# The transposes of the sample cache's compression as pairs of 64-row tiles

## The chip, the cores and the metric

The kernel runs on one core of one Trainium2 chip. The metric is the time of one execution on the device in microseconds (us); smaller is better. All data are float32. Engines are named as in the profile: PE is TensorE, PEld its weight load, DVE is VectorE, ACT is ScalarE, POOL is GpSimd, SP is SyncE.

## What is computed

One inference step through two layers, a convolution mixer and sparse attention, for a prompt of 512 tokens and for 8 sample sequences of 8 new tokens each with 2048 cached tokens. The change is in one part of the second layer: the compression of the cached keys and values of the samples. It doesn't need the first layer's output, so its work is laid beside the first layer's convolution.

```python
def compress(kseq, pe, w1, b1, w2):
    B, L = kseq.shape[:2]
    r = CMP_BLOCK // CMP_STRIDE                       # 32 // 16
    nchunk = L // CMP_STRIDE
    chunks = kseq[:, :nchunk * CMP_STRIDE].reshape(B, nchunk, CMP_STRIDE, N_KV, HEAD_DIM)
    w1r = w1.reshape(r, CMP_STRIDE, HEAD_DIM, CMP_HID)
    parts = jnp.einsum("bcsgd,jsdh->jbcgh", chunks, w1r)
    nc = nchunk - r + 1
    h = jnp.einsum("sd,sdh->h", pe, w1) + b1
    for j in range(r):
        h = h + parts[j][:, j:j + nc]
    return jnp.einsum("bcgh,hd->bcgd", jax.nn.silu(h), w2)
```

For each sample and for keys and values apart (16 units), the 2048 cached tokens are 128 chunks of 16 tokens, with 4 heads of 64 values. `parts` contracts over the token in the chunk and the value, so the data need these on the partitions, and the cache has the chunk there: each piece is transposed.

## The kernel before, in words

The program is written out by hand for each engine, with semaphores between them; each engine works its own list in order. Its first long stage is a loop over 16 tiles of 128 channels (`CT`), and in tile `ct` the unit `u = ct` of the compression is done as well. PE's list for a tile is: `product` (L1344, 16 products of 288 columns for the gate), `state_turn` (a few transposes), `turn(ct, 0)`, a second `product`, `latent` of the unit before (small products L1391 or L1396), then `turn(ct, 1)`, `hidden(ct, 0)`, `turn(ct, 2)`, `hidden(ct, 1)`, `turn(ct, 3)`, `hidden(ct, 2)`, `hidden(ct, 3)`. `STEPS` is 4, so there are 64 calls of `turn` and 64 of `hidden`.

A step `(u, k)` goes through three engines. ACT's `regroup` copies two token slots of the unit's cache rows into `rl`, two copies (L792) that raise `rl_ready`. PE's `turn` waits for that and for `xt_ev` (the two PSUM banks are free again), and transposes eight blocks of 128 chunks by 128 values (`rlf[:, g, h]`, head `g`, half `h`) with the identity as the moving operand, four into bank `TURN` and four into `TURN + 1` (banks 4 and 5); the last raises `turned_x`. ACT's `turned_out` copies the two banks into `xtr` (L784, twice, `xt_ev`), and PE's `hidden` multiplies them with the weights, eight products of 508 columns into bank 6 (L1367). PE does `turn(u, k + 1)` ahead of `hidden(u, k)`, so that ACT's copies have a block of products to lie beside. DVE computes the depthwise convolution of the prompt in the same stage (L1040), POOL that of the samples (L664 to L679). SP loads the weights (`load_weights`, L467) and the cache pages of a unit (`load_unit`, L480), each behind PE's or ACT's progress.

After the loop come 32 more blocks of `product` for the second gate, the normalisation, and the output product of the first layer (L1451), whose weights SP loads into `ring` behind `z_ps` and `st_sum`; then the attention layer. Its last part, over the samples, has in `step` both transposes of full tiles (L1640, L1675) and products over 8 new tokens only (L1654), of 8 rows.

Of the kernel before, what the change touches and what calls it, by code (L numbers as in the profile page):

```python
# [11 lines left out]
P = 128  # L12
# [13 lines left out]
NKV = 4  # L26
# [22 lines left out]
TURN, HID, MISC = 4, 6, 7  # L49
# [4 lines left out]
STEPS = 4  # L54
# [26 lines left out]
def build_program(nc, x_prompt, x_sample, state_conv, cache_kv, cache_win, page_table,  # L81
# [4 lines left out]
    with ctx:  # L86
        def sem(name):
            return ctx.enter_context(nc.semaphore(name))
# [3 lines left out]
        bank = [ctx.enter_context(nc.psum_tensor(f"bank{i}", [P, 512], F32)) for i in range(8)]  # L92

        def at(kib, n):

            o = int(kib * 256)
            assert o + n <= ARENA
            return arena[:, o:o + n]
# [6 lines left out]
        ident = at(54, P)  # L105
# [35 lines left out]
        rlf = at(13.5, 1024).rearrange("p (g h m) -> p g h m", g=NKV, h=2)  # L141
# [100 lines left out]
        xc_in = [sem(f"xc_in{c}") for c in range(XBUF)]  # L242
        rl_ready = sem("rl_ready")
        turned_x = sem("turned_x")
        xt_ev = sem("xt_ev")
        xt_used = sem("xt_used")
        h_silu = sem("h_silu")
# [1077 lines left out]
        def _(pe):  # L1325
# [22 lines left out]
            def turn(u, k):  # L1348
                pe.wait_ge(rl_ready, 2 * (u * STEPS + k + 1))
                if u or k:  # L1350
                    pe.wait_ge(xt_ev, 2 * (u * STEPS + k))
                for g in range(NKV):
                    for h in range(2):
                        col = (g % 2) * 256 + h * P
                        last = pe.transpose(bank[TURN + g // 2][:, col:col + P], rlf[:, g, h], ident)  # L1355
                last.then_inc(turned_x, 1)

            def hidden(u, k):
# [41 lines left out]
            for ct in range(CT):  # L1400
                if ct:
                    pe.wait_ge(gl_free, ct)
                product(2 * ct, GL, gl_ps)
                state_turn(ct)
                if ct:
                    turn(ct, 0)
                    pe.wait_ge(a_free, ct)
                product(2 * ct + 1, A, a_ps)
                if ct == 0:
                    turn(0, 0)  # L1410
                    pe.wait_ge(s_wc, 32)
                    pe.wait_ge(s_w2, 48)
                else:
                    latent(ct - 1)
                for k in range(1, STEPS):
                    turn(ct, k)
                    hidden(ct, k - 1)
                hidden(ct, STEPS - 1)
                if ct == 0:
                    pe.wait_ge(s_cbs, 2)  # L1420
                    pe.wait_ge(misc_ev, 1)
                    for s in range(2):
                        last = pe.matmul(bank[MISC][:, s:s + 1], cbs[:, s], ones[:, 0:1], start=True, stop=True)
                    last.then_inc(misc_ps, 1)
# [3 lines left out]
            for i in range(CT):  # L1428
# [5 lines left out]
                if i == 1:  # L1434
# [4 lines left out]
                    for h in range(2):  # L1439
                        pe.matmul(bank[4 + h][:, 0:HALF], ones, y_sum[:, h * HALF:(h + 1) * HALF], start=True, stop=True)  # L1440
                        last = pe.matmul(bank[6 + h][:, 0:HALF], ones, y_sq[:, h * HALF:(h + 1) * HALF], start=True, stop=True)
# [4 lines left out]
            for c in range(CT):  # L1446
                pe.wait_ge(yn_ready, c + 1)
                pe.wait_ge(ring_in[c % RING], 16 * (c // RING + 1))
                for t in range(TT):
                    r = ROWS[t]  # L1450
                    last = pe.matmul(bank[t][0:r, :], y[:, c, t * P:t * P + r], ring[:, c % RING], start=c == 0,  # L1451
                                     stop=c == CT - 1)
# [6 lines left out]
            for t in range(TT):  # L1459
                r = ROWS[t]  # L1460
                pe.wait_ge(o_free, t + 1)
                for c in range(CT):
                    last = pe.matmul(bank[t][0:r, :], y[:, c, t * P:t * P + r], wx[:, c], start=c == 0, stop=c == CT - 1)  # L1463
# [18 lines left out]
            with pe.Fori(0, 2) as it:  # L1482
                for k in range(KT):
                    pe.wait_ge(ring_in[k], it * 32 + 112)
                    for r in range(GRP):
# [3 lines left out]
                        for h in range(2):  # L1489
                            last = pe.matmul(bank[2 * r + h][:, 0:HALF], ring[:, k, r * P:(r + 1) * P],  # L1490
                                             xT[:, k, h * HALF:(h + 1) * HALF], start=k == 0, stop=k == KT - 1)
# [18 lines left out]
            for n in range(4):  # L1510
                for t in range(4):
                    col = (2 + 2 * (n // 2)) * 256 + (n % 2) * P
                    last = pe.transpose(bank[4 + n][:, t * P:(t + 1) * P], kvr[:, t, col:col + P], ident)
                last.then_inc(kt_ps, 1)
            for n in range(4):
                col = (2 + 2 * (n // 2)) * 256 + (n % 2) * P
                last = pe.transpose(bank[0][:, n * 64:(n + 1) * 64], kvr[0:64, 4, col:col + P], ident[0:64, 0:64])
            last.then_inc(kt_ps, 1)
            for m in range(8):
                last = pe.transpose(bank[1][:, m * 64:(m + 1) * 64], zr[0:64, 4, m * P:(m + 1) * P], ident[0:64, 0:64])  # L1520
# [6 lines left out]
            for n in range(4):  # L1527
                for k in range(4 * n, 4 * n + 4):
                    last = pe.transpose(bank[4 + n][:, (k % 4) * P:(k % 4 + 1) * P], rlp[k // 8][:, k % 8], ident)
                last.then_inc(xtp_ps, 1)  # L1530
            for k in range(16):
# [3 lines left out]
                h = bank[2 + s][:, 0:4 * PCN].rearrange("p (g n) -> p g n", g=4)  # L1535
                for j in range(2):
                    last = pe.matmul(h, wc[:, s, j, q], xtp[:, k, :, j:j + PCN], start=(q == 0 and j == 0),
                                     stop=(q == SP2 - 1 and j == 1))
# [4 lines left out]
            for g in range(2):  # L1543
                last = pe.matmul(bank[0][:, 0:2 * PCN].rearrange("p (a n) -> p a n", a=2), w2pad[:, g], hk[:, :, g],
                                 start=g == 0, stop=g == 1)
            last.then_inc(w2p_ps, 1)
            pe.wait_ge(hp_ev, 2)
            for g in range(NKV):
                last = pe.matmul(bank[1][0:PCN, g * HD:(g + 1) * HD], htp[:, 1, g * PCN:(g + 1) * PCN], w2v,
                                 start=True, stop=True)  # L1550
# [4 lines left out]
            for i in range(4):  # L1555
                for m in range(8):
                    last = pe.matmul(bank[i][:, m * 2 * PC:(m + 1) * 2 * PC], qT[:, m, i * P:(i + 1) * P],
                                     kctp[:, m // 4].rearrange("p g n -> p (g n)"), start=True, stop=True)
                last.then_inc(cs_ps, 1)
            pe.wait_ge(vbd_in, 64)  # L1560
            for i in range(4):
# [3 lines left out]
                for g in range(NKV):  # L1565
                    last = pe.transpose(bank[4 + i % 2][:, g * P:(g + 1) * P], pc[i % 2][:, g * P:(g + 1) * P], ident)
# [4 lines left out]
                for g in range(NKV):  # L1571
                    last = pe.matmul(bank[6 + g // 2][:, (g % 2) * 256:(g % 2 + 1) * 256], pcT[:, g * P:(g + 1) * P], vbd[:, g],
                                     start=True, stop=True)
# [4 lines left out]
            for gp in range(2):  # L1578
                with pe.Fori(0, 2) as it:
# [14 lines left out]
                    for u in range(33):  # L1594
                        if u + 2 < 32:
                            scores(u + 2)
                        if u < 32:
                            i = UNITS[u][1]
# [3 lines left out]
                            for k in range(i + 1):  # L1602
                                last = pe.transpose(bank[3 + u % 2][:, k * P:(k + 1) * P], prob[:, u % 3, k * P:(k + 1) * P], ident)  # L1603
                            last.then_inc(u_tp, 1)
                        if u >= 1:
                            v = u - 1
                            g2, i, br, c = UNITS[v]
# [3 lines left out]
                            col = (3 + 2 * br) * 256 + (gp * 2 + g2) * HD  # L1611
                            for k in range(i + 1):
                                last = pe.matmul(bank[5 + v % 3][:, 0:HD], probT[:, v % 2, k * P:(k + 1) * P], kvr[:, k, col:col + HD],  # L1613
                                                 start=k == 0, stop=k == i)
# [103 lines left out]
            for t in range(TT):  # L1718
                r = ROWS[t]
                for nh in range(2):  # L1720
# [4 lines left out]
                    for m in range(8):  # L1725
                        last = pe.matmul(bank[n % 8][0:r, :], oT[:, m, t * P:t * P + r], w_o[:, m, nh * 512:(nh + 1) * 512],  # L1726
                                         start=m == 0, stop=m == 7)
# [28 lines left out]
```

## Time and profile before

| | us |
|---|---|
| median of 3 runs | 1779.51 |
| the three runs | 1773.37, 1779.51, 1782.76 |
| the profiled execution, its own time | 1783.36 |
| its span in the profile | 1781.7 |
| mean granted clock of PE | 0.954 of full |
| busy PE / PEld / DVE / ACT / POOL | 1653.9 / 1069.0 / 888.9 / 489.6 / 467.3 |

Durations are those of one instruction from its start to its end. Instructions of PE overlap: the next starts before the one before has ended. So a group's mean duration is longer than the distance between two starts, and what a block of them takes is read from the start of the first to the start of what follows. In a timeline, a row gives the start of the first instruction of a group, the time from there to the end of its last, and their count. The rows are of the form `128*64 128x48`: rows times columns of the weights in the array, then the moving operand.

### The profile page before, as it was taken

Reading aid. Unit: us, or ns where it says so; the run is one execution under the profiler, and the core shown is the slowest. Engines: PE = TensorE matmul, PEld = TensorE weight load, DVE = VectorE, ACT = ScalarE, POOL = GpSimd, SP = SyncE. Lnnn points to the kernel's source line nnn. Section 1 sums busy time; section 2 is a strip of 40 time slices with the busy share of each in tenths; the row PEclk is TensorE's granted clock in tenths of the full one; section 3 lists DMA queues with packets and bytes.
Section 4 is the critical chain, followed back from the end, with each engine's and each line's share of the span. In section 5 each row is a group of like instructions: output and inputs, shape, how many; then the busy total and the mean of one; then the engine's idle time right before and its main releaser. Section 6 shows DMA issues by size and latency. Waiting matters only on the chain.

```text
span 1781.7 us, 24118 instructions
## 1 busy us (share of the span) xinstructions
PE 1653.9 (93%) x7005; PEld 1069.0 (60%) x7005; DVE 888.9 (50%) x1829; ACT 489.6 (27%) x1069; POOL 467.3 (26%) x520
## 2 busy tenths in 40 slices
PE   3999999999999999399989999998998979999897
PEld 3666666666666677233433375376777857777753
DVE  0678878887887760001320000017777754454334
ACT  1434334333433222100000000023666632323100
POOL 2656556646655521100000000002000023333100
PEclk9999999999999999799989999978999989999789
DMA  6553333333331424511002263103000045554511
GB/s 170 137 132 96 96 91 103 98 100 91 98 96 38 132 71 153 229 55 47 0 18 59 57 164 65 27 3 99 1 1 2 1 150 180 173 188 130 129 36 41
DMA packets 181431, 158.38 MB, mean 89 GB/s; under 512 B 52422, under 2 KB 164425, under 8 KB 181129
## 3 DMA queue, kind: packets, MB, share of 16 engines
q1 hardware_dynamic: 170518, 133.56, 26.0%
q0 software_dynamic: 6144, 16.79, 3.0%
q10 hardware_dynamic: 4664, 6.83, 1.3%
q8 instruction: 43, 0.70, 0.2%
q14 instruction: 62, 0.51, 0.1%
HBM read 150.31 MB, written 16.38 MB: 94 GB/s over the span
## 4 chain that ended last, share of the span: by engine, by line
PE 89%; DVE 2%; issue 2%; another core or an unknown queue 2%; ACTq 2%; ACT 2%; DMA 0%; POOLq 0%; SPq 0%; POOL 0%; DVEq 0%
PE bank L1344 21%; PE bank L1367 13%; PE bank L391 11%; PE bank L1654 5%; PE bank L1451 4%; PE bank L1589 4%; PE bank L1726 4%; PE bank L1463 4%; PE bank L1613 4%; PE bank L1490 3%; PE bank L1355 3%; PE bank L1698 3%; PE bank L1603 2%; PE bank L1675 2%
## 5 line engine op out<-in xcount | busy, mean ns | idle before, releaser
L1040 DVE SCALAR_TENSOR_TENSOR arena<-arena 128x512 f32<-128x512 f32 x464 | 424.6, 989 | 0.0
L1344 PE MATMUL bank<-arena 128*128 128x288 f32 x1536 | 380.0, 407 | 0.9 <-DVE arena L1007 0.9
L1344 PEld LDWEIGHTS bank<-arena 128*128 128x128 f32 x1536 | 291.3, 191 | 86.2 <-issue 8.3
L1367 PE MATMUL bank<-arena 128*128 128x508 f32 x512 | 239.6, 614 | 0.0
L391 PE MATMUL bank<-arena 128*128 128x512 f32 (+3 forms) x480 | 203.5, 571 | 2.7 <-DVE arena L1095 1.1
L1367 PEld LDWEIGHTS bank<-arena 128*128 128x128 f32 x512 | 93.2, 190 | 109.7 <-issue 109.7
L391 PEld LDWEIGHTS bank<-arena 128*128 128x128 f32 (+1 forms) x480 | 80.0, 193 | 125.9 <-issue 121.3
L434 DVE SCALAR_TENSOR_TENSOR arena<-arena,bank 128x512 f32<-128x512 f32 (+1 forms) x20 | 13.6, 682 | 262.0 <-PE bank L1451 176.6
L664 POOL TENSOR_TENSOR arena<-arena 128x248 f32<-128x248 f32 x128 | 134.0, 1081 | 1.3
L705 POOL MEMSET arena<- 128x1024 f32 x1 | 1.0, 951 | 467.5 <-ACT arena L922 467.5
L1654 PE MATMUL bank<-arena 128*128 128x64 f32 (+2 forms) x736 | 101.9, 295 | 3.3 <-DMA arena<-in_cache_kv_dram 3.3
L1451 PE MATMUL bank<-arena 128*128 128x512 f32 (+1 forms) x160 | 76.6, 624 | 30.6 <-DMA arena<-in_conv_w_out_dram 30.6
L1654 PEld LDWEIGHTS bank<-arena 128*128 128x128 f32 (+2 forms) x736 | 98.0, 212 | 6.9 <-issue 5.4
L1589 PE MATMUL bank<-arena 128*128 128x128 f32 (+3 forms) x256 | 99.5, 477 | 1.6 <-DVE arena L1154 1.6
L671 POOL TENSOR_TENSOR arena<-arena 128x1024 f32<-128x1024 f32 (+1 forms) x64 | 97.3, 1520 | 5.0
L784 ACT COPY arena<-bank 128x512 f32<-128x512 f32 x128 | 68.8, 589 | 106.3 <-PE bank L1355 88.9
L753 POOL DMA_DIRECT2D arena<-in_cache_kv_dram x128 | 71.0, 555 | 97.0 <-issue 97.0
L1613 PE MATMUL bank<-arena 128*128 128x64 f32 x640 | 87.1, 269 | 0.0
L1613 PEld LDWEIGHTS bank<-arena 128*128 128x128 f32 x640 | 82.9, 195 | 2.3 <-issue 0.2
L944 ACT ACTIVATE arena<-bank,arena 128x128 f32<-128x128 f32 (+3 forms) x128 | 67.8, 529 | 48.3 <-DVE arena L1192 47.1
L1698 PE MATMUL bank<-arena 128*128 128x512 f32 x160 | 77.4, 608 | 0.0
L1451 PEld LDWEIGHTS bank<-arena 128*128 128x128 f32 (+1 forms) x160 | 27.0, 185 | 79.7 <-issue 79.7
(218 smaller groups left out, 2003.9 us busy)
## 6 DMA issues: line engine op xcount, KB each, us to landing
arena<-in_cache_kv_dram SPq DMA_DIRECT2D x384, 128.0 KB, 3.4
arena<-in_conv_w_in_dram SPq DMA_DIRECT2D x48, 512.0 KB, 4.3
arena<-in_cache_kv_dram POOLq DMA_DIRECT2D x128, 128.0 KB, 3.1
arena<-in_nsa_w_in_dram SPq DMA_DIRECT2D x64, 128.0 KB, 2.3
arena<-in_cache_win_dram SPq DMA_DIRECT2D x16, 512.0 KB, 4.8
out_dram<-in_cache_win_dram SPq DMA_DIRECT2D x1, 8064.0 KB
arena<-in_nsa_w_in_dram SPq DMA_DIRECT2D x24, 256.0 KB, 2.6
arena<-in_x_prompt_dram SPq DMA_DIRECT2D x2, 2048.0 KB, 10.6
```

Source lines behind the costliest of these rows:

```text
L391: ins = pe.matmul(bank[t][0:r, 0:width], lhs(k, t), slot, start=first, stop=last_k)
L664: ch.mark(pool.tensor_tensor(terms[:, :, n, 0:TAPS], ups[c][:, :, n:n + TAPS], pars[:, ct:ct + 1, 0:TAPS].broadcast_to([P, NB, TAPS]), ALU ...
L671: ch.link(pool.tensor_tensor(flat[:, :, 0:half], flat[:, :, 0:half], flat[:, :, half:2 * half], ALU.add))
L1040: ch.mark(dve.scalar_tensor_tensor(part, src, w, part, ALU.mult, ALU.add))
L1344: last = pe.matmul(bank[pair + h][:, 0:HALF], wi[:, n % WSLOT, k], xT[:, k, h * HALF:(h + 1) * HALF], start=k == 0, stop=k == KT - 1)
L1367: last = pe.matmul(out, wc[:, s, j, h * STEPS + k], x4[:, h, :, j:j + NC], start=(k == 0 and h == 0 and j == 0), stop=(k == STEPS - 1 and ...
L1451: last = pe.matmul(bank[t][0:r, :], y[:, c, t * P:t * P + r], ring[:, c % RING], start=c == 0, stop=c == CT - 1)
L1463: last = pe.matmul(bank[t][0:r, :], y[:, c, t * P:t * P + r], wx[:, c], start=c == 0, stop=c == CT - 1)
L1589: pe.matmul(bank[u % 3][:, 0:n], qs[c][:, g2, i * P:(i + 1) * P], ktp[:, br, gp, 0:n], start=True, stop=True).then_inc(u_sc, 1)
L1613: last = pe.matmul(bank[5 + v % 3][:, 0:HD], probT[:, v % 2, k * P:(k + 1) * P], kvr[:, k, col:col + HD], start=k == 0, stop=k == i)
L1654: last = pe.matmul(bank[5 + g][:, 0:64].rearrange("p (q m) -> p q m", q=TS), v[:, g * P:(g + 1) * P], rhs, start=n == 0 and t == 0, stop=n ...
L1698: last = pe.matmul(s_bank[n][:, :], qb[:, c, g], ktb[n % 2][:, g], start=g == 0, stop=g == 1)
```

## The change

`turn` issues 16 transposes in place of 8, in two parts of 8. Each has 64 rows: `rows` is 0 to 63 or 64 to 127 of the chunks, and gives 64 columns of the output. In a part the instructions go in turns between the upper and the lower rows, and the upper ones write one bank while the lower ones write the other; in the second part the banks are exchanged. The last transpose of the first part raises the new semaphore `half_turned`, and PE waits for it ahead of the second part. What is computed is the same, and where it ends in the banks too.

```diff
@@ -242,6 +242,7 @@
         turned_x = sem("turned_x")
+        half_turned = sem("half_turned")
         xt_ev = sem("xt_ev")
@@ -1349,10 +1350,17 @@
                 pe.wait_ge(rl_ready, 2 * (u * STEPS + k + 1))
                 if u or k:
                     pe.wait_ge(xt_ev, 2 * (u * STEPS + k))
-                for g in range(NKV):
-                    for h in range(2):
-                        col = (g % 2) * 256 + h * P
-                        last = pe.transpose(bank[TURN + g // 2][:, col:col + P], rlf[:, g, h], ident)
+                for part in range(2):
+
+                    for i in range(4):
+                        for r in range(2):
+                            g, h = 2 * ((part + r) % 2) + i // 2, i % 2
+                            rows = slice(r * 64, (r + 1) * 64)
+                            col = (g % 2) * 256 + h * P + r * 64
+                            last = pe.transpose(bank[TURN + g // 2][:, col:col + 64], rlf[rows, g, h], ident[rows, rows])
+                    if part == 0:
+                        last.then_inc(half_turned, 1)
+                        pe.wait_ge(half_turned, u * STEPS + k + 1)
                 last.then_inc(turned_x, 1)
```

## Rows read from the trace of the kernel before

**Rows 1.** The page, busy us of an engine, share of the span, instructions.

```profile
PE 1653.9 (93%) x7005; PEld 1069.0 (60%) x7005; DVE 888.9 (50%) x1829; ACT 489.6 (27%) x1069; POOL 467.3 (26%) x520
```

**Rows 2.** Busy time by stretches, the stage of the 16 tiles first.

```profile
core 0: us, PE busy (x) PEld busy (x) DVE busy (x) ACT busy (x) POOL busy (x), PEclk, DMA share, GB/s
54.00:590.00 536.00, 533.60 (x2122) 348.28 (x2121) 447.60 (x538) 208.98 (x389) 312.39 (x281) 1.00 0.34 95
```

**Rows 3.** Waits of PE from 54 to 590 us (total, times, longest).

```profile
PE bank L1355 <- ACT arena L792: 2.4, 1, 2.4
```

**Rows 4.** The chain in order of time, in that stretch (start, us, what).

```profile
93.74 0.86 PE bank L1396 x4
94.60 0.87 PE bank L1355 x8
95.47 3.60 PE bank L1367 x8
99.07 0.87 PE bank L1355 x8
```

**Rows 5.** Waits of PE from 590 to 800 us.

```profile
PE bank L1451 <- DMA arena<-in_conv_w_out_dram: 30.6, 1, 30.6
```

**Rows 6.** Groups by form, the transposes of `turn` (busy us, mean ns).

```profile
L1355 PE MATMUL bank<-arena 128*128 128x128 f32 x512 | 66.8, 274 | 2.4 <-ACT arena L792 2.4
L1355 PEld LDWEIGHTS bank<-arena 128*128 128x128 f32 x512 | 59.2, 141 | 22.1 <-issue 21.1
```

**Rows 7.** The timeline, one step (start, us to the last end, engine, line).

```profile
302.65 1.03 PE L1355 MATMUL bank<-arena 128*128 128x128 f32 x8
303.53 3.76 PE L1367 MATMUL bank<-arena 128*128 128x508 f32 x8
303.73 1.07 ACT L784 COPY arena<-bank 128x512 f32<-128x512 f32 x2 [0.50 <-PE bank L1355]
304.69 1.15 ACT L792 COPY arena<-arena 128x512 f32<-128x512 f32 x2
307.13 1.03 PE L1355 MATMUL bank<-arena 128*128 128x128 f32 x8
```

**Rows 8.** Timeline of PE from 34 us, and L381's instructions (ns min/median/max).

```profile
34.25 0.54 PE L381 MATMUL bank<-arena 64*128 64x64 f32 x6
34.63 1.13 PE L1332 MATMUL bank<-arena 37*128 37x37 f32 x16
35.60 0.23 PE L1334 MATMUL bank<-arena 34*128 34x34 f32 x1
L381 PE MATMUL bank<-arena x112: 222/316/477, 24.1 to 1434.3; 128*128 128x128 f32 x96, 64*128 64x64 f32 x16
```

**Rows 9.** Timeline of PE and PEld, from 128 rows to 8.

```profile
1506.14 0.27 PE L1640 MATMUL bank<-arena 128*128 128x128 f32 x1
1506.35 0.32 PE L1654 MATMUL bank<-arena 8*128 8x64 f32 x1
1506.35 0.18 PEld L1654 LDWEIGHTS bank<-arena 8*128 8x128 f32 x1 [0.17 <-issue]
```

**Rows 10.** Timeline of PEld, from 128 rows to 64.

```profile
1185.88 0.18 PEld L1517 LDWEIGHTS bank<-arena 64*128 64x128 f32 x1 [0.33 <-issue]
```

**Rows 11.** Timeline of PE and PEld, from 8 rows to 128.

```profile
1548.47 0.38 PE L1654 MATMUL bank<-arena 8*128 8x64 f32 x2
1548.79 0.70 PE L1698 MATMUL bank<-arena 128*128 128x512 f32 x1
1548.79 1.13 PE L1698 MATMUL bank<-arena 128*128 128x512 f32 x2
1549.32 0.19 PEld L1698 LDWEIGHTS bank<-arena 128*128 128x128 f32 x1 [0.24 <-issue]
```

**Rows 12.** Timeline, PE behind a wait for ACT.

```profile
1274.98 0.19 ACT L944 ACTIVATION_READ_ACCUMULATOR arena<-bank,arena 128x1 f32 x1
1275.22 0.42 PEld L1603 LDWEIGHTS bank<-arena 128*128 128x128 f32 x4 [0.40 <-ACT arena L944]
1275.22 0.55 PE L1603 MATMUL bank<-arena 128*128 128x128 f32 x3 [0.26 <-ACT arena L944]
```

## The prediction

> **What bounds the kernel now.** The page's first section comes first: TensorE is busy for 1653.9 us of 1781.7 [rows 1], so the question is whether the stage that is changed is one in which TensorE is the bound. The loop over 16 channel tiles runs from 54 to 590 us; the table by stretches gives TensorE 533.60 of 536 us there at a granted clock of 1.00, so the upper of its two levels (2.4 GHz), while DVE has 447.60 and the others less [rows 2]. The list of waits of that stretch has one line for TensorE, 2.4 us, once, on ACT's regrouping copy [rows 3]. The chain of waits in order of time then shows the pattern to look for: 0.87 us of transposes (L1355, eight), 3.60 us of hidden products (L1367, eight), and so on without a gap [rows 4]. The reader sees that what TensorE gains or loses in `turn` is gained or lost by the whole, one for one. Nothing behind the stage takes it up either: the one long wait after it, 30.6 us on the output weights' DMAs [rows 5], is for transfers that SyncE issues in order behind TensorE's own progress (`z_ps`, `st_sum`), so they slide along.
>
> `turn` runs 4 times in each of 16 tiles: 64 times. A change of 10 ns in it is 0.64 us. About 8.9 us (0.5% of 1779.51) is what a measurement of this kernel can tell from no change; that is 139 ns a `turn`.
>
> **What is removed.** Eight transposes of 128 rows, 512 in all (duration 272 ns, [rows 6]); but they overlap, and what counts is from one start to the next: 302.65 to 303.53 for eight [rows 7], which is the chain's 0.87, or 109 ns each. From the first start to the start of the next product: 0.872 us.
>
> **What is added, a. The streaming.** Sixteen transposes of 64 rows by 128 columns, into 64 columns. The kernel before has this form in rows 0 to 63: in the sample tile's input, six start from 34.25 on and the next instruction at 34.63, so 63 ns each; and 16 of 37 rows take from 34.63 to 35.60, 61 ns each [rows 8]. So halving the columns saves less than half, and 16 of them one behind the other cost 16 x 62 = 0.99 us, more than 0.87. What decides is whether two halves, one in rows 0 to 63 and one in rows 64 to 127 with outputs in two banks, run side by side. No row of this trace has such a pair. Bounds: 62 ns for a half (nothing side by side), and 62 ns for a pair with 4 ns or 31 ns between its two. I take a pair in 62, evenly spaced, 31 ns a half. A part of eight then has its last start 7 x 31 = 217 ns behind its first (434 at the other end, 190 for the closest pairs).
>
> The Trainium skill, "TensorE: Matmul & The Clock Gate", Part 3, says that products in different row groups run concurrently, starting about 4 ns apart; the 190 ns are by that rule. Its Part 1 says that without hardware decoding the sequencer spends about 62 ns a matmul whatever its size; that would make it 434. The first page speaks for the pair, the second against it, and the rows with 61 to 63 ns fit either.
>
> **b. The switch of the row form.** The kernel before changes between 128 rows and few rows in the last stage, at the full clock. At 1506.14 starts the last transpose of 128 rows; the first of 8 rows starts at 1506.35, and the weight loader stood idle for 0.17 us [rows 9]. In `turn` the next starts after 0.109: the change costs 201 - 109 = 92 ns. That it isn't only forms of 8 rows shows at 1185.88: the first of 64 rows behind ones of 128, weight loader idle for 0.33 us at the lower clock [rows 10]. On the way back the last product of 8 rows starts at 1548.47 + 0.38 - 0.27 = 1548.58, the next of 128 rows at 1548.79, 200 ns later, and that one takes 0.70 us, where the second ends at 1548.79 + 1.13, 0.59 behind its own start of 1549.32 (its weights load from then on) [rows 11]. So 200 + 106 ns on the way out: the weights can't be loaded ahead. On the way in the uncovered load is that of a transpose: behind a stall three transposes take 0.55 us, that is two distances of 0.14 where 0.109 is usual, 59 ns together [rows 12].
>
> The Trainium skill's "TensorEngine Tiling (Array Packing)", Key Properties, states that changing the tiling mode drains TensorE; these rows agree, with 92 ns in, and it speaks against the change, since each of the 64 steps now changes twice. Were there no drain, the sum below would be that of the third rival.
>
> **c. The wait on `half_turned`.** Behind it on TensorE stand the second eight and everything after; ACT's copy waits for these as before. The wait sits on a weight load, whose matmul must first be complete: a 64-row transpose lasts 222 ns (the shortest of L381, [rows 8]). From the releaser's end to the weight load: ACT's accumulator read ends at 1274.98 + 0.19, the load starts at 1275.22, 50 ns [rows 12]. So 222 + 50 + 2 = 274, say 276 ns from the last start of the first part to the first of the second, and again 59 ns of uncovered weight load.
>
> **d. What moves elsewhere.** ACT's two copies take 1.07 us, its two regrouping copies 1.15, done by 305.84, and TensorE is then in a block of products until 307.13 [rows 4, 7]: they hang on `turned_x`, from which that distance is unchanged, so their cover of 1.3 us stays. No DMA is moved. The stage before the first turn is untouched. Idle pieces of 0.2 us in a stretch with clock 1.00 I cost at nothing for the clock.
>
> **Sum for one `turn`.** In: 92. First part: 59 + 217. Wait: 276. Second part: 59 + 217. Out: 200 + 106. Together 1226 ns, against 872: 354 ns more. Times 64: 22.7 us. The bounds with a pair in 62: 1172 with close pairs (+300 ns, 19.2 us) up to some 24 us if the wait takes 20 ns more. The profiled execution took 1783.36 us (span 1781.7 and 1.7 around it), so 1806.0; it lies 3.9 above the median of the three runs, 1779.51, from which the forecast is 1802. Of this case alone the range is 1796 to 1808.
>
> **Rivals.**
> 1. No two halves run side by side (62 ns a half): the parts are 493 ns each, the sum 92 + 493 + 276 + 493 + 306 = 1660, 788 more, 50.4 us: 1830. For it: all rows with such short transposes have 61 to 63 ns [rows 8], and the 37 columns of the one are no faster than the 64 of the other, so something else than the streaming sets this pace. Against it: all of them use the same rows of the array, and what sets the pace there (the load of 128 columns of weights, say) need not hold between two halves in different rows.
> 2. Each change between the upper and the lower rows drains too: fourteen distances of 200 ns instead of 31, 92 + 59 + 1400 + 276 + 59 + 1400 + 306 = 3592, 174 us more: 1954. For it: 200 ns at each change of form [rows 11]. Against: it is one form, 64 rows, all along.
> 3. No drain between 128 and 64 rows here: 217 + 276 + 59 + 217 + 62 = 831, 41 less, 2.6 us: 1777, no change that can be told. Against it speak rows 9 to 11.
> 4. The other side, faster: no drain, and a pair takes as long as its 64 columns stream, 0.109 / 2 = 54 ns, its two halves 4 ns apart. A part is 3 x 54 + 4 = 166; 166 + 276 + 59 + 166 + 54 = 721, 151 less, 9.7 us: 1770. Its place is the stretch between two blocks of L1367, its price is paid by removing 0.87 us there; it decides from below 0.73 us a `turn`. Against it: the wait alone takes 276 of the 872, so both parts together must stay under some 400 ns with nothing paid for the switch, while rows 9 to 11 show the switch paid.
>
> **How the numbers follow.** Forecast 0.52, rival 1 0.25, rival 2 0.04, rival 3 0.11, rival 4 0.08. Faster by over 0.5%: rival 4, 0.08. Within: rival 3, 0.11. Slower: 0.81. The range takes in rival 3 at 1777 and rival 1 at 1830 with 4 us for the step of the wait: 1776 to 1834; out of it stay rivals 2 and 4, 0.12, and the scatter of the cases. The time is that of the forecast, 1802.
>
> **What would show it.** In the changed kernel's profile: 1024 transposes of 64 rows at the new lines; in the timeline about 1.23 us from the first transpose's turn to the first L1367, in two clusters of eight with a hole of some 0.28 us; the weight loader idle for about 0.1 to 0.2 us ahead of each first transpose and ahead of each L1367; starts 31 ns apart on the mean (62: rival 1; 200: rival 2); the stretch of the 16 tiles 22.7 us longer, its clock at 1.00; everything behind it as long as before. I am wrong if products follow the last transpose within 0.1 us, or if TensorE gets a second waiting line in that stretch.

## The result and the profile after

| | before | after |
|---|---|---|
| median, us (6 runs each) | 1780.55 | 1795.47 |
| the runs | 1773.37 to 1782.76 | 1791.17 to 1800.13 |
| ratio, 95% interval | | 1.009, 1.0065 to 1.0114 |
| profiled execution, its span | 1783.36, 1781.7 | 1800.13, 1798.3 |

The changed kernel is slower by 14.9 us, 0.9%. The forecast was 22.7 us more, with a range of 1776 to 1834.

All line numbers of `turn` and `hidden` move: the transposes are L1360 and the hidden products L1375. In the table by stretches the stage of the 16 tiles keeps its granted clock of 1.00, and TensorE stands idle for 6.4 us of it where it was 2.4 [rows 2]:

```profile
core 0: us, PE busy (x) PEld busy (x) DVE busy (x) ACT busy (x) POOL busy (x), PEclk, DMA share, GB/s
54.00:606.00 552.00, 545.63 (x2628) 334.79 (x2627) 446.43 (x538) 208.98 (x389) 312.44 (x282) 1.00 0.31 92
```

The chain of waits in order of time, in the same stretch as [rows 4] (start, us, what):

```profile
97.09 0.86 PE bank L1404 x4
97.95 0.41 PE bank L1360 x8
98.36 0.04 issue
98.41 0.46 PE bank L1360 x8
98.87 3.80 PE bank L1375 x8
102.67 0.41 PE bank L1360 x8
```

A step of `turn` and `hidden` takes 102.67 - 97.95 = 4.72 us where it took 99.07 - 94.60 = 4.47 [rows 4]. Two places changed: the transposes from 0.87 to 0.92, and the products behind them from 3.60 to 3.80. Most of the loss stands in the rows of the products, which the change doesn't touch. 0.25 us times 64 is 16 us. The lines of the transposes and of the hidden products, with the times of their first and last start, give the length of the stage; before:

```profile
L1355 PE MATMUL bank<-arena x512: 270/272/418, 54.2 to 590.0; 128*128 128x128 f32 x171
L1367 PE MATMUL bank<-arena x512: 608/612/1051, 58.9 to 596.9; 128*128 128x508 f32 x171
```

and after:

```profile
L1360 PE MATMUL bank<-arena x1024: 221/223/295, 56.8 to 607.3; 64*128 64x64 f32 x171
L1375 PE MATMUL bank<-arena x512: 608/612/1214, 61.2 to 614.3; 128*128 128x508 f32 x171
```

The last hidden product starts 17.4 us later, but 2.6 of that lie ahead of the first transpose. From the first transpose to the last hidden product it is 557.5 us where it was 542.7, 14.8 more. The one long wait behind the stage, 30.6 us in [rows 5], is 29.3:

```profile
PE bank L1459 <- DMA arena<-in_conv_w_out_dram: 29.3, 1, 29.3
```

One `turn` in the timeline (rows of PE and PEld, from four windows). The first row is what precedes; the transposes start at 311.82, the second part at 312.34, the next product at 312.74:

```profile
311.08 0.81 PE L1404 MATMUL bank<-arena 128*128 128x254 f32 x3
311.82 0.46 PE L1360 MATMUL bank<-arena 64*128 64x64 f32 x8
311.82 0.32 PEld L1360 LDWEIGHTS bank<-arena 64*128 64x128 f32 x8 [0.33 <-issue]
312.34 0.33 PEld L1360 LDWEIGHTS bank<-arena 64*128 64x128 f32 x8 [0.20 <-PE bank L1360]
312.34 0.47 PE L1360 MATMUL bank<-arena 64*128 64x64 f32 x8
312.74 0.72 PE L1375 MATMUL bank<-arena 128*128 128x508 f32 x1
```

The weight load and the first transpose start at the same instant, 311.82, so nothing was loaded ahead, and the loader was idle for 0.33 us until then; it is idle again for 0.20 us at the wait, where the releaser is PE itself. The first product behind takes 0.72 us, where one usually takes 0.61 (3.76 us for eight in [rows 7] are seven distances of 0.45 and the last one's 0.61): its weights were not loaded ahead either. Eight transposes go by in 0.46 us, of which 0.22 is the duration of the last, so their starts lie within 0.24. The wait's 0.20 us of idle loader come 64 times; the group's line of its instructions has them:

```profile
L1360 PE MATMUL bank<-arena x1024: 221/223/295, 56.8 to 607.3; 64*128 64x64 f32 x171
  PE bank L1360: 12.8, 64
```

From the starts of all instructions, as medians over the steps (ns):

| | forecast | after |
|---|---|---|
| change of form, ahead of the first transpose | 92 | 89 |
| first start to last start, part 1 | 276 | 241 |
| to the first start of part 2 | 276 | 286 |
| part 2 | 276 | 241 |
| to the first product | 200 | 153 |
| uncovered weight load of that product | 106 | 102 |
| sum, less 872 | +354 | +240 |

240 ns times 64 are 15.4 us, and the medians are 14.9 apart.

### The profile page after: what moved, and what is told of

The parts are those of the page before. It is cut to its first block, busy times and chain, and to the rows that moved or that the text cites. A ratio compares the mean times of both kernels' runs of the same rounds, so it can differ in the third digit from the quotient of the medians.

```text
span 1798.3 us, 25142 instructions
## 1 busy us (share of the span) xinstructions
PE 1666.7 (93%) x7517; PEld 1055.9 (59%) x7517; DVE 888.3 (49%) x1829; ACT 489.6 (27%) x1069; POOL 466.9 (26%) x520
## 4 chain that ended last, share of the span: by engine, by line
PE 89%; DVE 3%; issue 2%; another core or an unknown queue 2%; ACTq 2%; ACT 2%; DMA 0%; POOLq 0%; SPq 0%; POOL 0%; DVEq 0%
PE bank L1345 21%; PE bank L1375 13%; PE bank L392 11%; PE bank L1662 5%; PE bank L1459 4%; PE bank L1597 4%; PE bank L1734 4%; PE bank L1471 4%; PE bank L1621 4%; PE bank L1498 3%; PE bank L1360 3%; PE bank L1706 3%; PE bank L1611 2%; PE bank L1683 2%
## 5 line engine op out<-in xcount | busy, mean ns | idle before, releaser
L1375 PE MATMUL bank<-arena 128*128 128x508 f32 x512 | 244.7, 624 | 0.0
L1375 PEld LDWEIGHTS bank<-arena 128*128 128x128 f32 x512 | 93.0, 189 | 113.2 <-issue 109.9
L392 PEld LDWEIGHTS bank<-arena 128*128 128x128 f32 (+1 forms) x480 | 80.0, 193 | 125.9 <-issue 121.5
L1459 PE MATMUL bank<-arena 128*128 128x512 f32 (+1 forms) x160 | 76.7, 625 | 29.3 <-DMA arena<-in_conv_w_out_dram 29.3
L793 ACT COPY arena<-arena 128x512 f32<-128x512 f32 x128 | 73.3, 627 | 0.1
```

Of the source, the lines that this page charges most:

```text
L392: ins = pe.matmul(bank[t][0:r, 0:width], lhs(k, t), slot, start=first, stop=last_k)
L793: act.copy(rl[:, h], xc[:, u % XBUF, h, 2 * k:2 * k + 2].rearrange("p t (g d) -> p g t d", g=NKV)).then_inc(rl_ready, 1)
L1375: last = pe.matmul(out, wc[:, s, j, h * STEPS + k], x4[:, h, :, j:j + NC], start=(k == 0 and h == 0 and j == 0), stop=(k == STEPS - 1 and ...
```

## The experiments

Ten kernels. The comparisons are with the kernel before in the same session (1779.0 to 1779.7).

**E1, the wait taken away by another choice of banks.** All upper halves go to bank 4, all lower ones to bank 5; ACT's copies put them in place with a strided output.

```diff
-                for part in range(2):
-                    for i in range(4):
-                        for r in range(2):
-                            g, h = 2 * ((part + r) % 2) + i // 2, i % 2
...
-                        pe.wait_ge(half_turned, u * STEPS + k + 1)
+                for i in range(8):
+                    for r in range(2):
+                        g, h = i // 2, i % 2
+                        rows = slice(r * 64, (r + 1) * 64)
+                        last = pe.transpose(bank[TURN + r][:, i * 64:(i + 1) * 64], rlf[rows, g, h], ident[rows, rows])
...
-                    act.copy(xtr[:, k % 2, h * 512:(h + 1) * 512], bank[TURN + h][:, :]).then_inc(xt_ev, 1)
+                    act.copy(xtr[:, k % 2].rearrange("p (i r m) -> p r i m", i=8, r=2)[:, h],
+                             bank[TURN + h][:, :].rearrange("p (i m) -> p i m", i=8)).then_inc(xt_ev, 1)
```

> The changed kernel without half_turned and its wait: all upper halves go to bank 4 and all lower ones to bank 5, eight pairs in one piece, and ACT's two copies put them in place. Theory (the wait is dear, 284 ns from the last start of part 1 to the first of part 2, and 49 ns of uncovered weight load behind it): from the first transpose to L1367 some 641 ns in place of 917 (49 + 7 x 62 + 4 + 154), 276 less in each of 64 steps, 17.7 us: 1778 us, about 2 us below the kernel before. Rival (what costs is to issue 16 transposes and to change the row form; the wait lies beside the drain anyway and is worth its 60 ns alone): 4 us less, 1791. Rival 2 (ACT's copies with a strided output take longer than their cover): a wait of L1360 or L1375 for ACT appears.

Measured: 1776.79 us, ratio to before 0.999 (0.9974 to 1.0006). The chain:

```profile
96.82 0.64 PE bank L1358 x16
97.47 3.80 PE bank L1370 x8
101.27 0.64 PE bank L1358 x16
```

The sixteen take 0.64 us, as expected. The wait was worth 18 to 19 us (by the ratios and by the medians), and with it gone the change as a whole is worth nothing that the times can tell: 0.87 - 0.64 = 0.23 us is won in the transposes, and 0.20 of it goes into the 3.80 of the products' row. In the trace the stage, from the first transpose to the last hidden product, takes 539.9 us where it took 542.7 before. No wait for ACT appeared, so the strided copies stay under their cover.

**E2, the order in a part.** `for r` outside, `for i` inside: four upper halves, then four lower ones.

```diff
-                    for i in range(4):
-                        for r in range(2):
+                    for r in range(2):
+                        for i in range(4):
```

> The changed kernel with the order in a part changed: four upper halves, then four lower ones; the same 16 transposes, banks and wait. Theory (a pair takes the time of one because its halves alternate in the queue): starts 62 ns apart, a part of 483 ns in place of 240, 486 ns more a step, 31 us: 1826. Rival (the engine takes the lower halves out of the queue beside the upper ones whatever the order): no change, 1795. Rival 2 (only the two in the middle meet): three of eight distances less than 62, some 1822.

Measured: 1797.13 us (0.9% above before, 1.0067 to 1.0123). My theory of the order was wrong, and its rival is right: a part took 250 ns in place of 241, not 483. The median distances are 13, 98, 14, 48, 14, 47, 14 ns. The fourth start comes 125 ns behind the first; four halves in the same rows would need more (E8 has 61 to 64 for each further one, and so have the transposes into 64 columns of [rows 8]), so a lower half, fifth or later in the list, has most likely started ahead of upper ones that precede it: the halves met their partners all the same, at a few ns more. The records don't name the rows of a transpose, so the overtaking is inferred and not seen.

**E8, both halves in the same rows.** `rows = slice(0, 64)` for both; the lower 64 chunks are left out of the computation and the upper ones stand twice.

> The changed kernel with both halves of every pair taken from the upper 64 rows (the lower 64 chunks are left out of the computation, and the upper ones stand twice). Theory (a second half is free only because it uses other rows of the array): 62 ns a half, a part 483 ns in place of 240, 486 ns more a step, 31 us: 1826. Rival (the halves overlap by their banks or by the queue, whatever the rows): no change, 1795.

Measured: 1827.4 us (ratio 1.0271, 1.0247 to 1.0296). A part takes 0.65 us in the chain:

```profile
100.06 0.65 PE bank L1360 x8
100.72 0.04 issue
100.76 0.71 PE bank L1360 x8
101.47 3.80 PE bank L1375 x8
105.27 0.65 PE bank L1360 x8
```

The first distance of a part is 111 ns (the uncovered load is in it), all further ones are 61 to 64. Banks and order are those of the changed kernel, so what makes the second half of a pair free (3 ns) is that it uses the other rows of the array. This is rival 1's time, 1830, reached by taking the overlap away.

**E3, the wait alone**, in the kernel before, between the fourth and the fifth transpose of 128 rows.

```diff
                 for g in range(NKV):
                     for h in range(2):
...
+                    if g == 1:
+                        last.then_inc(half_turned, 1)
+                        pe.wait_ge(half_turned, u * STEPS + k + 1)
```

> The kernel before, with eight transposes of 128 rows, and a wait for the fourth ahead of the fifth. Theory (a wait on the engine's own last matmul costs its duration, about 52 ns to wake and an uncovered weight load, less the usual distance): 272 + 54 + 59 - 109 = 276 ns a step, 17.7 us: 1798. Rival (most of what stands at the wait in the changed kernel is special to the 64-row form): under 150 ns, less than 10 us: 1790 or less.

Measured: 1799.74 us (ratio 1.0122, 1.0095 to 1.0149, so 17 to 27 us more). The chain, and who waited:

```profile
97.10 0.45 PE bank L1356 x4
97.55 0.04 issue
97.59 0.66 PE bank L1356 x4
98.25 3.61 PE bank L1371 x8
```

```profile
  PE bank L1356: 18.9, 64
```

0.87 us became 1.15, 277 ns a step by the medians of starts, 17.7 us for 64, which lies in the interval. The products keep their 3.61. The parts, by the starts: 331 ns from the fourth start to the fifth, which is the fourth's duration of 272 and 59 to wake, and 56 of uncovered load behind it, less the usual distance of 109. In the 64-row form it is 286 (223 and 63), 49 of load, less the usual 59. So a wait on the engine's own last matmul costs 0.28 us in either form (917 - 642 ns from the changed kernel to E1), and what is paid is that matmul's duration to its end and the restart, not the time to the next start.

**E4, the change of form alone**, and **E5, its counterpart**: one redundant transpose ahead of the eight of the kernel before, of 64 rows or of 128, into the place that the first of the eight overwrites.

```diff
+                pe.transpose(bank[TURN][:, 0:64], rlf[0:64, 0, 0], ident[0:64, 0:64])      # E4
+                pe.transpose(bank[TURN][:, 0:P], rlf[:, 0, 0], ident)                      # E5
                 for g in range(NKV):
```

> The kernel before, with one more transpose ahead of the eight in each step: 64 rows, into the place that the first of the eight then overwrites. Theory (each change of the row form drains the array, and the load behind it is uncovered): 89 ns in, 154 to the first of 128 rows, about 55 for its load: 298 ns a step, 19.1 us: 1800. Rival (no drain, the form costs nothing): one start more, 62 ns, 4 us: 1784.5.

> The kernel before with a ninth transpose of 128 rows ahead of the eight in each step, as the counterpart to the added one of 64 rows (1803.5). Theory: 109 ns a step, 7.0 us: 1787; so some 230 ns a step of what the 64-row one costs more than its start is the change of the form. Rival (any instruction added there costs about the same, 370 ns a step by that run): 1803.

Measured: E4 1803.48 us (ratio 1.0136, 1.0108 to 1.0163), E5 1789.18 (1.0054, 1.0036 to 1.0072). The chains of E4 and of E5:

```profile
97.82 0.20 PE bank L1352
98.02 1.02 PE bank L1356 x8
99.04 3.60 PE bank L1368 x8
102.65 0.20 PE bank L1352
```

```profile
97.07 0.11 PE bank L1352
97.18 0.87 PE bank L1356 x8
98.06 3.61 PE bank L1368 x8
101.66 0.11 PE bank L1352
```

By the starts, E4's small transpose comes 89 ns late, the one behind it 203 ns after it, with 56 ns of uncovered load: 349 ns a step, 22 us; the full one costs 109 ns, 7 us. (E4's expectation took 154 for the 203: the way out is 153 behind a part of eight and 203 behind a first transpose, which is itself stretched by 50 ns of uncovered load.) So the 64-row transpose costs 240 ns a step more than a full one. Taken against its own pace of 62 ns, the change of form there and back is 287 ns, with both uncovered loads of transposes in it.

**E6 and E7, fewer changes of form.** If the price is per change, more transposes between two changes must pay. Three of a tile's four turns go in one block: turn 1 to banks 4 and 5, turn 2 to 0 and 1, turn 3 to 2 and 3, then all four hidden products; `rl` gets four places, and the ring of cache pages two slots for three. E6 has this with E1's pairs, E7 with the 128-row transposes of before.

```diff
+TB = (TURN, TURN, GL, A)
...
-XBUF = 3
+XBUF = 2
...
                 for k in range(1, STEPS):
                     turn(ct, k)
-                    hidden(ct, k - 1)
-                hidden(ct, STEPS - 1)
+                for k in range(STEPS):
+                    hidden(ct, k)
```

> The version without the wait (pairs by bank, 1776.8), with three of a tile's four turns in one block ahead of all four hidden products: turn 1 to banks 4 and 5, turn 2 to 0 and 1, turn 3 to 2 and 3; rl gets four places (the cache ring two slots in place of three). Theory (what is left to pay is the change of the row form, some 290 ns a block with the uncovered loads): one block of 24 pairs takes 49 + 23 x 62 + 4 + 154 = 1633 ns in place of three times 641, and two entries of 90 and two uncovered loads of 102 fall away: 674 ns a tile, 10.8 us: 1766 us, 0.8% below the kernel before. Rival (the queue holds no more than a few pairs ahead, so a long block falls to 62 ns a half): the block takes 3.0 us, 1.4 more a tile, 22 us: 1788. Rival 2 (ACT's copies, now behind the block, come late): a wait of L1367's successor for ACT shows.

> The same block of three turns, the same buffers and banks, with the kernel before's transposes of 128 rows. Theory (merging pays only by saving changes of the row form, and here is none): 1780 within 4 us. Rival (the order or ACT's relief pays by itself): as low as the merged kernel with pairs, 1766.

Measured: E6 1778.7 (ratio 0.9994, 0.998 to 1.0007), E7 1787.87 (1.0041, 1.0026 to 1.0057). Neither theory had that: E6 was 12.7 us over, E7 8 us. The block itself took 1655 ns (1633 expected), so the gain was there. The waits of PE in E6 show a new one (E7 has its like, 8.6 us, once). In the timeline ACT's copy of turn 2 stood in its queue behind the regrouping for the next unit, whose pages land only then. While TensorE still waited its granted clock fell to half, and it stayed there for 10 us (the mean from 56 to 100 us is 0.84, in E9 0.96); the 16 products behind the wait took 10.24 us, where 16 take 7.40 in the changed kernel. The waits and the clock are about 11 of the 12.7 us:

```profile
PE bank L1375 <- ACT arena L786: 8.3, 2, 7.8
```

```profile
75.99 1.14 ACT L795 COPY arena<-arena 128x512 f32<-128x512 f32 x2 [13.84 <-DMA arena<-in_cache_kv_dram]
77.04 1.06 ACT L786 COPY arena<-bank 128x512 f32<-128x512 f32 x2
78.15 6.19 PE L1375 MATMUL bank<-arena 128*128 128x508 f32 x7 [7.79 <-ACT arena L786]
```

**E9 and E10, the same two with ACT's order mended in tiles 0 and 1** (the next unit is regrouped behind all copies out of the banks).

```diff
-                    if ct + 1 < UNIT:
+                    if 1 < ct < UNIT - 1:
                         regroup(ct + 1, k - 1)
...
-                    regroup(ct + 1, STEPS - 1)
+                    for k in range(0 if ct < 2 else STEPS - 1, STEPS):
+                        regroup(ct + 1, k)
```

> The merged kernel with pairs (1778.7), but in tiles 0 and 1 ACT regroups the next unit's rows only after all copies out of the banks. Theory (the block took the 1655 ns that were forecast, and the 10.8 us went into one new wait of 7.8 us in the first tile, where the next unit's cache pages had not landed and ACT's copy out of banks 0 and 1 stood behind the regrouping in its queue, and into 10 us at the lower clock behind it): 7.8 + 0.5 of waits and some 4 us of clock come back: 1766 to 1768, 0.7% below the kernel before. Rival (the wait only moves to the next turn, since the pages come when they come): 1778.

> The same correction in the merged kernel with transposes of 128 rows (1787.9). Theory (merging saves nothing without a change of the row form): 1780 within 3 us, so the pairs' gain of the kernel beside it comes from pairs and saved changes alone. Rival: as low as with pairs.

Measured: E9 1768.64 us, ratio to before 0.9941 (0.9923 to 0.9959), the first version that is faster than before beyond its interval, and faster than the changed kernel by 27 us; E10 1779.77, ratio 1.000 (0.9986 to 1.0013). The chains of E9 and of E10, one tile:

```profile
95.47 1.66 PE bank L1364 x48
97.13 14.60 PE bank L1376 x32
111.73 7.76 PE bank L1350 x32
```

```profile
96.06 2.62 PE bank L1361 x24
98.68 13.49 PE bank L1373 x30
```

24 of the old transposes take 2.62 us, 48 of the new ones 1.66; the same block, with nothing to save on changes of form, gains nothing (E10). From E1 to E9 it is 8.2 us, where 10.8 were expected for two changes there and back a tile that fall away; the rest is within the scatter of the runs. The traces show it more closely, by the stage's first transpose and last hidden product; E1:

```profile
L1358 PE MATMUL bank<-arena x1024: 221/223/275, 57.0 to 589.9; 64*128 64x64 f32 x171
L1370 PE MATMUL bank<-arena x512: 608/612/1048, 60.8 to 596.9; 128*128 128x508 f32 x171
```

and E9:

```profile
L1364 PE MATMUL bank<-arena x1024: 221/223/366, 56.0 to 571.4; 64*128 64x64 f32 x171
L1376 PE MATMUL bank<-arena x512: 608/612/1213, 62.0 to 585.6; 128*128 128x508 f32 x171
```

That is 539.9 and 529.6 us, 10.3 of the 10.8; with 128-row transposes it is 542.7 before and 542.6 in E10. 10.3 us over 32 changes there and back are 322 ns each.

## Why the prediction was right

**The bound.** TensorE's time in the stage went through one for one: 240 ns a step by 64 are 15.4 us, and 14.9 were measured. No second line of waits came up on PE, and what lies behind the last hidden product kept its length within 1 us (1184.8 and 1184.0).

**The pairs (a).** Chosen between 62 ns a half and 62 a pair, without a row that showed a pair, so this was a judgement and not a reading. The pair is right: E8 puts rival 1 at 1827. Of the two spacings within a pair I took the even one, and the trace has the close one, 3 ns and 59; with the load at 49 in place of 59 that makes 35 ns less a part, 4.5 us in all. The lower bound of that term, 190, with the measured load of 49 is 239, against 241 measured.

**The change of form (b).** Drain in 89 (92 forecast), uncovered load of a product 102 (106): shown by the rows of before and again by E4 against E5. Rival 3 (no drain) is out, and rival 4 with it. The size that was off is the way out, 153 for 200. The 200 were read behind a product of 8 rows, which lasts 270 ns by its record; the last transpose of the pairs lasts 222. The traces tie the two together: wherever the form changes, the next instruction starts 70 ns ahead of the recorded end of the last one, both ways (200 behind 270 in the rows of before, 203 behind 272 in E4, 152 behind 222 in the changed kernel, and on the way in 540 behind 610), where it is 161 to 163 ahead of it within the 128-row form. So what should have been carried over was the distance from the end, not from the start. What sets the 70 was not tried, and the ends of matmuls are modelled in a profile. The term cost the forecast 3.0 us.

**The wait (c).** 286 for 276, and 49 ns of uncovered load for 59. E3 gives it alone in the old form (277 ns net), E1 by its absence (276 ns by the starts, 18 to 19 us by the times). It is the largest term: more than the whole difference to the kernel before.

**The sum** was 114 ns a step too high: 70 from the spacing of the pairs and the lighter load (2 x 35), 47 from the way out, 4 and 3 from the loads and the drain, less 10 for the wait. Nearly all the errors point the same way, so nothing came right by cancelling; the slowdown is a third smaller than forecast, and 1795.47 lies just under the 1796 to 1808 that the sum alone gave. **The cover (d)** held; no wait of ACT's copies appeared in the changed kernel. One sign was badly sized: the weight loader, said to be idle for 0.1 to 0.2 us ahead of each first transpose, was idle for 0.33 in the turn shown, because that span also holds what the product before leaves it idle for. The starts of the matmuls are the better measure.

The Trainium skill's "TensorE: Matmul & The Clock Gate", Part 3, gave 4 ns between the two of a pair, and the trace agrees with 3. The 62 ns a matmul that its Part 1 gives for the case without hardware decoding are not a floor here: two transposes go in 62 ns.

## What to carry to other kernels

Two transposes of 64 rows in different halves of the rows do run in the time of one of them, but going in and out of the form costs about 290 ns ahead of transposes (E4) and about 320 ahead of products of 508 columns (E1 against E9), with the loads that aren't hidden, so work of one form belongs in long blocks: blocks of 8 pairs broke even here, and with three of four joined to 24 the kernel won 0.6%. A wait of TensorE on its own last matmul cost 0.28 us, the matmul's duration and the restart; with the banks chosen by the row tile (E1) none was needed. Read such costs off the rows of the neighbour, since they stand there as a longer first product and an idle weight loader, not in the rows of the changed line.

## What the runs showed that I had not expected

TensorE seems to start a 64-row transpose ahead of earlier ones in its list when the other half of the rows is free: four upper halves followed by four lower ones took 250 ns, where 62 ns each is the pace within the same rows (E2, E8); which transpose overtook is inferred. And small transposes within the same rows keep a pace of 61 to 64 ns whether they have 64 rows and 64 columns or 37 and 37 [rows 8], so two halves in the same rows take 124 ns where one of 128 rows takes 109: without the overlap, halving loses.
